# Decode key chunks scored one turn sooner, their loads ahead of biases and sliding keys, gathered rows handled one by one, and another order around the first gathers

**Profiler page.** How to read it: one execution, slowest core, us unless ns; L and a number is a source line. 1 busy time by engine, 2 the same in 40 slices (tenths; PEclk the granted TensorE clock), 3 DMA queues, 4 the chain that set the end, 5 groups by cost and what they waited for, 6 DMA issues and landing times.

```text
span 1037.4 us, 15260 instructions
## 1 busy us (share of the span) xinstructions
PE 844.6 (81%) x4621; PEld 473.0 (46%) x4621; DVE 608.2 (59%) x1574; ACT 363.2 (35%) x1127; POOL 409.3 (39%) x448
## 2 busy tenths in 40 slices
PE   7999999979999976788785767776877987777775
PEld 6886566666687842253432333122322222222232
DVE  0002267570034689878777667687886577767664
ACT  1233144441001442643443433423323232333532
POOL 3320122232200544554455555544344445445450
PEclk9999999989999998899989999779999899999999
DMA  8985599899996999999999999999999899999995
GB/s 323 333 301 193 211 385 304 287 346 351 378 396 202 344 381 415 419 419 419 419 419 419 419 419 419 410 389 416 405 420 418 353 421 420 421 419 420 420 417 217
DMA packets 78282, 386.13 MB, mean 372 GB/s; under 512 B 9091, under 2 KB 17803, under 8 KB 44101
## 3 DMA queue, kind: packets, MB, share of 16 engines
q0 software_dynamic: 46320, 309.65, 73.6%
q1 hardware_dynamic: 27236, 69.77, 18.8%
q10 hardware_dynamic: 4656, 5.86, 1.6%
HBM read 382.20 MB, written 7.23 MB: 375 GB/s over the span
## 4 chain that ended last, share of the span: by engine, by line
PE 40%; DMA 34%; DVE 10%; issue 7%; ACT 5%; POOL 3%; DVEq 0%; ACTq 0%; POOLq 0%
DMA big<-peer_uv,idx_r 33%; PE ps L1077 7%; PE ps L1559 6%; DVE big L2169 5%; PE ps L1140 4%; PE ps L1541 3%; POOL big L690 3%; PE ps L1114 3%; PE ps L1359 3%; PE ps L1226 2%; PE ps L1331 1%; ACT wts L925 1%; PE ps L1382 1%; ACT kv_n L929 1%; PE ps L1171 1%
## 5 line engine op out<-in xcount | busy, mean ns | idle before, releaser
L690 POOL DMA_INDIRECT big<-peer_uv,idx_r x264 | 312.9, 1185 | 341.5 <-PE ps L1559 138.3
L2169 DVE CUSTOM_DVE_ANT_0 big<-big,x_n 128x1024 f32<-128x1024 f32 x256 | 312.3, 1227 | 137.8 <-DMA big<-peer_uv,idx_r 134.0
L1559 PE MATMUL ps<-big,kv_n 128*128 128x512 f32 x512 | 243.0, 619 | 79.8 <-ACT kv_n L929 79.5
L1541 PE MATMUL ps<-big,kv_n 64*64 64x512 f32 x1024 | 148.4, 703 | 85.8 <-ACT kv_n L929 85.8
L1559 PEld LDWEIGHTS ps<-big,kv_n 128*128 128x128 f32 x512 | 94.8, 195 | 228.1 <-ACT kv_n L929 131.3
L919 ACT ACTIVATE gel<-dots 128x2 f32<-128x2 f32 x131 | 26.6, 203 | 382.8 <-DVE dots L2169 382.7
L1541 PEld LDWEIGHTS ps<-big,kv_n 64*64 64x64 f32 x1024 | 37.0, 148 | 153.5 <-ACT kv_n L929 127.3
L929 ACT ACTIVATE kv_n<-cst,wts 128x128 f32<-128x128 f32 (+1 forms) x262 | 90.1, 391 | 4.3
L1077 PE MATMUL ps<-xT_r,ring 128*128 128x264 f32 x352 | 80.5, 392 | 5.3 <-DMA xT_r<-xT 5.2
L1077 PEld LDWEIGHTS ps<-xT_r,ring 128*128 128x128 f32 x352 | 67.9, 193 | 17.5 <-DMA ring<-wall 5.7
L925 ACT ACTIVATE wts<-gk,gel 128x1 f32<-128x1 f32 (+1 forms) x254 | 61.1, 287 | 12.1
(11 more groups left out here) (423 smaller groups left out, 1121.5 us busy)
## 6 DMA issues: line engine op xcount, KB each, us to landing
ring<-wall SPq DMA_DIRECT2D x50, 512.0 KB, 7.5
ring<-pack_kv SPq DMA_DIRECT2D x42, 320.0 KB, 5.4
ring<-pack_kv POOLq DMA_DIRECT2D x34, 320.0 KB, 5.7
big<-pack_cmp POOLq DMA_DIRECT2D x42, 128.0 KB, 4.0
pg_r<-pack_kv SPq DMA_DIRECT2D x16, 320.0 KB, 5.7
pg_r<-pack_kv POOLq DMA_DIRECT2D x16, 320.0 KB, 6.0
big<-peer_uv,idx_r POOLq DMA_INDIRECT x264, 11.6
big<-wall SPq DMA_DIRECT2D x2, 2048.0 KB, 11.0
```

What stands on the lines that cost most here:

```text
L690: pool.indirect_dma_start(uv_rows[:, slot, :], None, a["peer_uv"], off).then_inc(uv_in[slot], 16)
L1541: last = mm(ps[to:to + HD, 4 + half, :], at[tokens, tokens], row[tokens, c * 512:(c + 1) * 512], start=start, stop=stop, tile_position=(ha ...
L1559: return mm(ps[:, 4 + 2 * tt + c, :], at, row, start=False, stop=stop)
L2169: v.tensor_tensor_reduce(out=uv_rows[:, slot, 0:D], in0=uv_rows[:, slot, 0:D], in1=hrow, scale=1.0, scalar=0.0, op0=ALU.mult, op1=ALU.add, ...
```

**Starting point.**

| what | value |
|---|---|
| median of 3 runs | 1039.66 us |
| profiled execution, its own time | 1039.01 us |
| its span in the profile | 1037.4 us |
| mean granted TensorE clock | 0.955 |
| TensorE / VectorE / ScalarE / GpSimd busy | 81% / 59% / 35% / 39% |
| indirect gathers | 264, on one DMA queue with 73.6% of the 16 engines' time |
| first gather issued | 342.51 us |

**Computes.**

```python
s = einsum('bhqd,bhqkd->bhqk', q, k) * scale + bias      # MoBA, selected and sliding branches of NSA
m = sigmoid(gA) * (oA @ w_branch_a) + sigmoid(gB) * (oB @ w_branch_b)
h = LN1(alpha * x + m @ w_out)
# expert layer: 8 heads x 16 experts for each of 264 tokens, D_MODEL = 1024, f32
s = einsum('nhcd,hckd->nhck', q, keys); sv, si = top_k(s, 16)
fs, fpos = top_k(pair sums, 16);        g = softmax(fs)
act = gelu(einsum('nd,nhkd->nhk', h, u_tab[eidx]))
f = einsum('nhk,nhkd->nd', g * act, v_tab[eidx])
y = LN2(alpha * h + f)
```

**Patch.** Decode chunk `u` is scored in turn `u` (before: in turn `u+1`), each turn before its `values`. SyncE loads whole chunks 1 and 2 and three weight tiles after chunk 4; GpSimd issues biases and sliding keys once chunk 1 has landed. VectorE's first half of key maxima stands one turn sooner. In the expert stage, waits, gelu, weights and refills go row by row. Around the first gathers, branch products 6 and 7 stand ahead of first queries 2 and 3, a fourth gated sum stands ahead of the first gather, and copies, look-ups and output products have another order. Around the decode rows' turn, the four products that spread the last norm's rows move by a few places.

```diff
-BRANCH_BANK = (4, 6, 2, 4, 6, 2, 0, 4)
+BRANCH_BANK = (4, 6, 2, 4, 6, 2, 6, 4)
 # SyncE
             load_chunk(sp, range(4), 1, kv_in)
-            load_chunk(sp, range(2), 2, kv_in)
-            for n in range(W_MRG + MRG_EARLY, W_MRG + MRG_EARLY + PGRING):
-                weight(n)
+            load_chunk(sp, range(4), 2, kv_in)
             for c in range(KEY_SETS, 2 * NB):
                 load_chunk(sp, range(2), c, kv_in)
+                if c == KEY_SETS + 1:
+                    for n in range(W_MRG + MRG_EARLY, W_MRG + MRG_EARLY + PGRING):
+                        weight(n)
 # GpSimd
             pool.wait_ge(w_used, W_MRG)
-            pool.dma_start(biasd, ...)
-            pool.dma_start(bias_n, ...)
-            pool.dma_start(win_k, ...)
...
+            pool.wait_ge(kv_in[1], 64)
+            pool.dma_start(biasd, ...)
+            pool.dma_start(bias_n, ...)
+            pool.dma_start(win_k, ...)
-            for c in range(2, 2 * NB):
+            for c in range(KEY_SETS, 2 * NB):
                 load_chunk(pool, range(2, 4), c, kvp_in)
...
-            for n in range(3):
+            for n in range(4):
                 gated_sum(n)
...
                 for g in range(TURN_G):
-                    if not zero:
-                        pool.wait_ge(v_used, turn * SLOTS + (UNROLL * (g + 1) - SLOTS))
-                        pool.sem_inc(idx_go, 1)
                     for s in range(UNROLL):
                         slot = g * UNROLL + s
+                        if not zero:
+                            pool.wait_ge(v_used, turn * SLOTS + (slot + 1 - SLOTS))
+                            pool.sem_inc(idx_go, 1)
...
-                        if zero and 0 < slot < ON_POOL - 2:
-                            gated_sum(slot + 2)
+                        if zero and slot < ON_POOL - 4:
+                            gated_sum(slot + 4)
 # ScalarE, weights()
-                act.wait_ge(dot_sb, g * UNROLL + UNROLL)
-                nc.scalar.activation(gel[:, q, :], dots[:, q, :], ACT.Gelu).then_inc(gel_sb, 1)
...
                 for s in range(UNROLL):
-                    own.loose(nc.scalar.activation(wts[:, q, s:s + 1], weight_of(s), ACT.Copy, scale=gel[:, q, s:s + 1]))
-                own.settle()
-                for s in range(UNROLL):
+                    act.wait_ge(dot_sb, g * UNROLL + (s + 1))
+                    nc.scalar.activation(gel[:, q, s:s + 1], dots[:, q, s:s + 1], ACT.Gelu).then_inc(gel_sb, 1)
...
+                    own(nc.scalar.activation(wts[:, q, s:s + 1], weight_of(s), ACT.Copy, scale=gel[:, q, s:s + 1]))
                     nc.scalar.activation(out, src, ACT.Copy, scale=wts[:, q, s:s + 1]).then_inc(diag_sb, 1)
 # ScalarE around the decode rows' turn
-            last_norm_rows(0)
             for q in range(TURN_G):
                 weights(TURN_G * SAMPLE_TURN + q, q, ..., sample=True)
+                if q == 0:
+                    last_norm_rows(0)
+                if q == 3:
+                    last_norm_rows(1)
             heads(1, SAMPLE_AFTER, 6)
-            last_norm_rows(1)
 # TensorE, turns
                 rows_to_columns(u, u % 4)
-                if u:
-                    decode_scores(u - 1)
+                decode_scores(u)
                 values(u, u // 4, u % 4)
...
-            decode_scores(15)
 # TensorE around the first gathers
             other_branch(5)
+            other_branch(6)
+            other_branch(7)
             first_query(2)
             first_query(3)
             pe.wait_ge(q0_sb, 4)
-            other_branch(6)
-            other_branch(7)
-            pe.wait_ge(ocp_sb, 12)
-            first_keys(2)
-            first_keys(3)
...
             other_out(0)
             other_out(1)
+            pe.wait_ge(ocp_sb, 12)
+            first_keys(2)
+            first_keys(3)
+            other_out(2)
             mix_rows(0)
-            other_out(2)
+            other_out(3)
             mix_rows(1)
-            other_out(3)
-            mix_rows(2)
 # VectorE
-                if u == NB:
+                if u == NB - 1:
                     key_half(0)
...
             find(0, 0, 4)
+            dve.wait_ge(idx_st, 1)
+            look_up(8, eidx[:, 0, 8:16], e_sb)
             for n in range(ON_POOL, 8):
                 gate_sum(n, others, BRANCH_BANK[n], m_sb)
-            dve.wait_ge(idx_st, 1)
-            look_up(8, eidx[:, 0, 8:16], e_sb)
-            mix_others(0, 1)
             normalise(0, 0, 1)
             dot(0, 0, 0, x_n[:, 0, :])
```

More of the change, by code:

```diff
@@ L618, in _ @@
             pool.wait_ge(w_used, W_MRG)
-            pool.dma_start(biasd, a["bias_d"].rearrange("p (m k) -> p m k", m=2)).then_inc(biasd_in, 16)
-            pool.dma_start(bias_n, a["bias_n"]).then_inc(biasd_in, 16)
-            pool.dma_start(win_k, a["win_kT"].rearrange("b p k -> p b k")).then_inc(winpg_in, 16)
             pool.wait_ge(proj_sb, T_MRG + 2)
@@ L635, in _ @@
             pool.engine_nop().then_inc(qbd_sb, 1)
-            for c in range(2, 2 * NB):
+            pool.wait_ge(kv_in[1], 64)
+            pool.dma_start(biasd, a["bias_d"].rearrange("p (m k) -> p m k", m=2)).then_inc(biasd_in, 16)
+            pool.dma_start(bias_n, a["bias_n"]).then_inc(biasd_in, 16)
+            pool.dma_start(win_k, a["win_kT"].rearrange("b p k -> p b k")).then_inc(winpg_in, 16)
+            for c in range(KEY_SETS, 2 * NB):
                 load_chunk(pool, range(2, 4), c, kvp_in)
@@ L915, in weights @@
             def weights(g, q, weight_of, sample=False):
-                act.wait_ge(dot_sb, g * UNROLL + UNROLL)
-                nc.scalar.activation(gel[:, q, :], dots[:, q, :], ACT.Gelu).then_inc(gel_sb, 1)
-                if not (isinstance(g, int) and g < GROUPS):
-                    act.wait_ge(v_used, g * UNROLL + (UNROLL - GROUPS * UNROLL))
-                act.wait_ge(gel_sb, g + 1)
-                for s in range(UNROLL):
-                    own.loose(nc.scalar.activation(wts[:, q, s:s + 1], weight_of(s), ACT.Copy, scale=gel[:, q, s:s + 1]))
-                own.settle()
-                for s in range(UNROLL):
+                for s in range(UNROLL):
+                    act.wait_ge(dot_sb, g * UNROLL + (s + 1))
+                    nc.scalar.activation(gel[:, q, s:s + 1], dots[:, q, s:s + 1], ACT.Gelu).then_inc(gel_sb, 1)
+                    if not (isinstance(g, int) and g < GROUPS):
+                        act.wait_ge(v_used, g * UNROLL + (s + 1 - GROUPS * UNROLL))
+                    act.wait_ge(gel_sb, g * UNROLL + (s + 1))
+                    own(nc.scalar.activation(wts[:, q, s:s + 1], weight_of(s), ACT.Copy, scale=gel[:, q, s:s + 1]))
                     out, src = (diag[:, q, s, 0:NB], cst[:, C_KRED:C_KRED + NB]) if sample else (diag[:, q, s, :], ident)
@@ L961, in _ @@
             keep_out(4)
-            first_features(2)
+            expert_exps(1, 0)
+            nc.scalar.activation(warm[:, :], ez[:, 0:UNROLL], ACT.Gelu)
             keep_out(5)
-            first_features(3)
-            expert_exps(1, 0)
             keep_out(6)
             keep_out(7)
[L969 to L972, removed]
+            first_features(2)
+            first_features(3)
             def mix_features(n):
@@ L979, in mix_features @@
                 nc.scalar.copy(mixT[:, n % 2, :], ps[:, n % 2, P:T]).then_inc(mixt_sb, 1)
-            for p in range(4):
-                mix_features(p)
+            mix_features(0)
+            head_group(0, 0, 0)
+            mix_features(1)
+            act.wait_ge(mp_sb, 4)
+            first_scores(2)
+            first_scores(3)
+            mix_features(2)
+            mix_features(3)
             for g in range(ITEM_HEADS * GROUPS):
@@ L986, in _ @@
                     nc.scalar.sqrt(dev1[:, 0, 1:3], dev1[:, 1, 1:3]).then_inc(std_sb, 1)
-                head_group(0, *divmod(g, GROUPS))
+                if g:
+                    head_group(0, *divmod(g, GROUPS))
                 if g in (1, 2):
@@ L1213, in decode_scores @@
                 if c == 0:
+                    pe.wait_ge(proj_sb, T_MRG + 2 + MRG_EARLY)
                     pe.wait_ge(qbd_sb, 1)
@@ L1218, in decode_scores @@
                 held, turn = c % KEY_SETS, c // KEY_SETS
-                pe.wait_ge(kv_in[held], 32 * (turn + 1) + (32 if held < 2 else 0))
-                if c > 1:
-                    pe.wait_ge(kvp_in[held], 32 * (turn if held < 2 else turn + 1))
+                pe.wait_ge(kv_in[held], 32 * (turn + 2))
+                if turn:
+                    pe.wait_ge(kvp_in[held], 32 * turn)
                 f, l = b == 0, b == NB - 1
@@ L1438, in other_branch @@
             def other_branch(n, ms=range(2)):
-                if n in (3, 4, 7):
-                    pe.wait_ge(ocp_sb, 2 * (n - 2 if n < 7 else 4))
+                if n in (3, 4, 6, 7):
+                    pe.wait_ge(ocp_sb, 2 * (n - 2 if n < 6 else 11 - n))
                 branch(n, others, BRANCH_BANK[n], w_used, ms)
@@ L1484, in mix_rows @@
```

(26 more changed lines are left out.)

**Forecast.** TensorE and short vector chains bound the kernel up to the first gather at 342.51 us, DMA from about 350 us. Gains of 2 + 0.5 + 0.5 + 2.5 = 5.5 us gave 1034 us, range 1028 to 1040 us.

**Effect.** Change in run time: +0.36%.

The changed kernel is slower. Its median is 1045.06 us (5 runs, 1044.47 to 1045.63) against 1039.82 us for the kernel before on the same chip (5 runs, 1039.47 to 1044.7); the medians lie 5.2 us apart, and the ratio over all these runs is 1.0036, with a 95% interval of 1.0022 to 1.005. The profiled execution has a span of 1042.5 us against 1037.4 us.

The account below looks back on a forecast made before the run.

Parts of the forecast that it names:

- Delaying the biases should cost nothing there: Before the first gather, in the attention turns: issuing the biases later was to cost no time.
- Starts 2 us sooner: Attention stage up to the first gather: sooner scores give about 1.5 us, exchanged branch products up to 1; put at 2 us.
- Key chunks behind late biases: Strongest case against: late key chunks, more and smaller ScalarE operations and semaphore steps leave stream holes; 1043 us, slower chance 0.07.
- Row by row changes almost nothing, about 0.5 us: Saturated expert stretch away from the first gathers: single-row release gains about 0.5 us at the stream's few dips.
- Moving the norm rows gives 2.5 us: Decode rows' turn, stream at 295 GB/s at 820 us: moving norm rows out of the way gains 2.5 us.
- Around the first gathers: Stream at the first gathers: earlier dots and row-by-row release mend 1.5 us, two gated sums cost up to 1; net 0.5.

**Why the prediction was wrong.**

**Main cause.** The change scores each chunk of decode keys (four pages of one decode row) one attention turn sooner, and moves loads for it, in a stretch where DMA has hardly any slack. The prediction took the sooner scores as pure filling of TensorE's idle time. Instead TensorE stalled for key pages, in the changed kernel 6.58 us for chunk 3, and its granted clock fell to 0.50, the 1.2 GHz level, in the stall and stayed there up to 162 us. With everything changed except this attention part, the time was 0.9962 of the time before, with no wait for a chunk; with the scores alone one turn sooner beside that, it was 1.0035. That step costs 7.6 us by the ratios (8.5 us between the medians): stalls at chunks 1, 2 and 3, 6.4 us in all, the same fall of the clock, and a first gather 7.6 us later. In the kernel before, DMA is already at a share of 1.02 and 1.03 with 380 and 399 GB/s from 130 to 150 us, and with that same attention stage, in the kernel with row-by-row handling alone, chunk 3 was already waited for 1.40 us.

**How 7.8 us come together in the changed kernel.** Compare the start of the scores in the same turn. In turn 2 the changed kernel is 1.7 us ahead (142.85 us against 144.53): the kernel before had a clock of 0.55 and 0.60 from 138 to 142 us, the changed one 1.00. In turn 3 it is 5.0 us behind (153.67 against 148.70), after the wait of 6.6 us. In turn 4 it is 8.5 us behind (161.26 against 152.79): 3.5 us more, at the lower clock. In the last turn it is 8.8 us behind. One chunk's products, about 1.5 us, no longer follow the turns, and TensorE begins the next stage at 214.26 us against 206.55, 7.7 us late. The first gather was 7.8 us late.

**"Delaying the biases should cost nothing there."** This step failed together with the one judged next. Delayed until chunk 1 had landed, biases and sliding keys left DMA partly idle: 3.9 MB moved between 120 and 140 us, against 5.4 MB with them put back in their place. Putting them back alone let chunk 3 be scored at 149.62 us in place of 153.67, and brought the kernel from 1.0036 to 0.9999 (on two chips). The other move of loads goes the other way: with sooner scores and the biases in their old place, chunk 3 was scored at 153.62 us with three weight tiles (1.5 MB) issued ahead of it, and at 149.62 us with the tiles behind chunk 4; the time was 1.0035 and 0.9999. So the two moves cancel, and that loads as changed and loads as before gave the same with sooner scores (1.0036 and 1.0035) is a balance of the two, not a fixed time at which the bytes arrive. Even the better order kept 4.0 us of waits for chunks 1, 2 and 5 and stayed behind the 0.9962 without the attention part. The parts do not add up: the moved loads with the scores in their old turn took 1048.05 us in a single execution, with the first gather at 354.42 us. Why that is later still than with sooner scores is only partly known: 1.7 us at a lower clock ahead of chunk 0, a wait of 3.25 us for chunk 5 and about 6 us of slower turns behind it are in the trace.

**"Starts 2 us sooner."** This is the term that failed by most. The idle 1.45 us of TensorE in the first turn were filled as I said (0.23 us were left), so that part was read rightly. But I treated TensorE as the only limit of that stage, and never asked when the chunks land. The first gather came 7.8 us later, not 2 us sooner. The other part of this term, up to 1 us from the exchanged branch products, did not show: with the attention stage as before and the new order behind it, the first gather was issued at 342.84 us, against 342.51 us before.

**"Key chunks behind late biases."** The strongest way to the other side named this, with 1043 us, but at a chance of 0.07 for a time over 0.5% slower. The late biases were a right danger, worth about 4 us. The fall of the clock was missing in it, and so was the cost of the sooner scores themselves. Standing behind the biases in one queue is not the whole reason: with the biases moved to ScalarE's queue at the same moment, chunk 3 was scored 5.6 us sooner, but the waits for chunks grew from 6.6 to 8.9 us in all, and the kernel took 1.006 of the time before, no better than the 1.0036 of the whole change.

**"Row by row changes almost nothing, about 0.5 us."** Mis-sized. The row-by-row handling alone gave a ratio of 0.997, about 3 us, although ScalarE's gelu calls doubled from 131 to 262 in the changed kernel. A gather's median time from issue to landing between 450 and 550 us grew from 12.5 to 14.7 us with it, at the same 419 GB/s. I read this as more rows waiting in the queue, so that dips of the stream are bridged. At the decode rows' turn, 815 to 830 us, the kernel before lost (168 + 124 + 65) x 5 / 419 = 4.3 us of stream; with row-by-row handling alone this was 1.1 us. Not all of that need be its doing: the granted clock from 810 to 820 us was 0.56 and 0.76 in the kernel before, and 0.76 and 1.00 with row-by-row handling, and no run separates the two.

**"Moving the norm rows gives 2.5 us."** The dip was real and is gone (419 GB/s), but in the kernel with row-by-row handling and the norm rows in their old place 3.2 of its 4.3 us were gone already. The prediction put the dip down to TensorE's late start, after 1.69 us of waiting; it left out that TensorE was then at the lower clock level (0.50 from 812 to 816 us). All the rest of the change together (row by row, the order around the first gathers, the norm rows) gave 0.9962, beside 0.997 for row by row alone, on another chip; the intervals overlap, so the share of the other two parts stays open.

**Around the first gathers.** I put a better stream there at a gain of 0.5 us. From 342 to 400 us the stream averaged 381 GB/s before, 387 GB/s with row-by-row handling alone, and 393 GB/s with the new order as well: at 419 GB/s each of these steps is 0.8 us. That agrees with the size, in one trace of each kernel; no run settles it beyond the noise.

**What to carry to other kernels.**

Before work is moved sooner into an engine's idle gap, look at what feeds it: where the stream is full, its data comes sooner only if something else goes behind it, and here the gap of 1.45 us became a wait of 6.6 us further on. A load moved later helps only if the stream stays full meanwhile; look for windows whose share falls below 1, since bytes not moved there are missing later. Test a bundle of changes by its parts, and do not expect the parts to add up: here one step cost 7.6 us and hid a gain of about 4 us, and two moves of loads of 4 us each cancelled.

**What the runs showed of the hardware that was not expected.**

The clock's fall behind a stall can cost more than the stall, and it isn't in proportion to it. After a wait of 6.58 us the granted clock was 0.50 up to 162 us, and the turn behind took 7.6 us where the next one took 4.5. After one of 3.25 us it was 0.50 for the whole stretch from 170 to 180 us, and two turns took 14.3 us together where they took 8.3 in the kernel before. After waits of 2.15 and 1.52 us, in the run with the biases put back, it was 1.00 from 140 to 170 us. In the changed kernel the fall began inside the wait, when TensorE had been idle since 147 us. The columns are the window and its length, busy us and instructions of TensorE, its weight loads, VectorE, ScalarE and GpSimd, the granted clock, the DMA share and GB/s:

```profile
146.00:148.00 2.00, 1.09 (x12) 0.82 (x10) 1.69 (x7) 0.87 (x4) 0.54 (x1) 1.00 1.02 390
148.00:150.00 2.00, 0.00 (x0) 0.00 (x0) 0.00 (x0) 0.77 (x6) 0.00 (x0) 0.70 1.04 396
150.00:152.00 2.00, 0.00 (x0) 0.00 (x0) 0.00 (x0) 0.00 (x0) 0.00 (x0) 0.50 1.02 400
```

The small gap that the change filled may have had a price of its own. With the 1.45 us of idle time in the first turn, the granted clock was below 1.00 between 130 and 150 us in three of four traces (0.91 and 0.92 in the kernel before); in the four traces with the gap filled it was 1.00 from 130 to 140 us. No run was made to test this.

Moving 3.3 MB from GpSimd's queue to ScalarE's did not relieve TensorE, which waits for the keys: its waits for chunks went from 6.6 to 8.9 us.
